# GpSimd's low-half subtraction of a weight block in two instructions of 512 columns

### What is the reference?

```python
h = rms_norm(x, g_mix)
z = h @ w_in                                   # conv GLU, retention, latent attention, gates
y_a = conv_branch(...)                         # causal depthwise conv of 31 taps, LayerNorm, swish, projection
y_b = retention(...) @ w_ret_out
y_c = latent_attention(...) @ w_mla_out        # the sample token also attends to a paged cache of 2048 rows
x = x + (sig(g_a)*y_a + sig(g_b)*y_b + sig(g_c)*y_c) @ w_out
hf = rms_norm(x, g_ffn)
x = x + (silu(hf @ w_gate) * (hf @ w_up)) @ w_down        # 1024 -> 2816 -> 1024
x = x + sigmoid(rms_norm(x, g_ple) @ w_ple_gate) * (p @ w_ple_proj)
```

### What does the change do?

The subtraction of a block, one instruction over 1024 columns, becomes two over 512 columns each (G is 512): first the left half of the block, then the right half. The wait on `w_high` stays ahead of the first, and the signal of `w_split` stands on the second alone. Nothing is moved past another instruction, and no other engine's program changes. The 14 blocks whose low half VectorE makes (L2313) stay as they are. In the changed file the line of both instructions is L590, and lines below are one further.

```diff
                 pool.wait_ge(w_high.s, SPLIT_NO[n] + 1)
-                pool.tensor_tensor(w_lo[n % RAW][:, :], w_raw[n % RAW][:, :], w_hi[SPLIT_NO[n] % HIGH][:, :].bitcast(F32), ALU.subtract)\
-                    .then_inc(w_split.s, 1)
+                for half in (slice(0, G), slice(G, 2 * G)):
+                    ins = pool.tensor_tensor(w_lo[n % RAW][:, half], w_raw[n % RAW][:, half], w_hi[SPLIT_NO[n] % HIGH][:, half].bitcast(F32), ALU.subtract)
+                ins.then_inc(w_split.s, 1)
```

### Where does the old version spend its time?

The page is one execution under the profiler, slowest core; times in us unless marked ns, Lnnn a source line. Parts: engine busy times, 40 slices in busy tenths (PEclk is TensorE's granted clock), DMA queues, the critical chain, the costliest instruction groups (busy, mean ns, idle before and its releaser), DMA issues.

```text
span 1243.2 us, 16222 instructions; the slowest of 8 cores (1232.0 to 1243.2 us)
## 1 busy us (share of the span) xinstructions
PE 1004.6 (81%) x6269; PEld 814.6 (66%) x6269; DVE 747.2 (60%) x1040; ACT 603.0 (49%) x1120; POOL 694.4 (56%) x287
## 2 busy tenths in 40 slices
PE   3967765899878799898898998788887798679865
PEld 3966754789855689898888998675444493322232
DVE  4798699354464454477777014944885665636674
ACT  3622335356455555544554547335567345335554
POOL 3764335049610026757777977357884516747576
PEclk9978897899977899899999999799788788789977
DMA  8743330255410014564444574337784406479873
GB/s 288 229 142 102 104 101 18 68 161 182 151 44 1 1 52 162 160 212 158 158 155 160 172 225 153 102 120 244 230 234 136 135 1 204 150 244 323 297 239 121
DMA packets 55957, 190.64 MB, mean 153 GB/s; under 512 B 8390, under 2 KB 11782, under 8 KB 55240
## 3 DMA queue, kind: packets, MB, share of 16 engines
q1 hardware_dynamic: 52808, 183.00, 46.2%
q0 software_dynamic: 288, 4.72, 1.2%
q10 hardware_dynamic: 2784, 1.89, 0.5%
HBM read 186.51 MB, written 3.07 MB: 152 GB/s over the span
## 4 chain that ended last, share of the span: by engine, by line
PE 35%; DVE 23%; ACT 11%; issue 5%; DMA 4%; POOL 2%; ACTq 0%; DVEq 0%
PE bank L601 7%; PE bank L602 7%; PE bank L603 7%; DVE zt L2197 4%; DMA w_raw<-in_stream 4%; ACT w_hi L1307 4%; DVE zt L2194 3%; PE bank L1024 2%; PE bank L1009 2%; POOL w_lo L589 2%; PE bank L1010 2%; DVE x_sel L2376 1%; ACT et L1315 1%; PE bank L958 1%; DVE zl L2323 1%
## 5 line engine op out<-in xcount | busy, mean ns | idle before, releaser
L589 POOL TENSOR_TENSOR w_lo<-w_raw,w_hi 128x1024 fp32r<-128x1024 f32 x281 | 692.2, 2485 | 528.7 <-ACT w_hi L1307 528.3
L1307 ACT ACTIVATE w_hi<-w_raw 128x1024 fp32r<-128x1024 f32 x295 | 306.6, 1051 | 218.0 <-DMA w_raw<-in_stream 110.9
L601 PE MATMUL bank<-h_hi,w_hi 128*128 128x258 f32 x1032 | 307.6, 298 | 69.0 <-DVE zt L1909 24.7
L602 PE MATMUL bank<-h_lo,w_hi 128*128 128x258 f32 x1032 | 300.4, 291 | 0.0
L603 PE MATMUL bank<-h_hi,w_lo 128*128 128x258 f32 x1032 | 299.3, 290 | 0.0
L601 PEld LDWEIGHTS bank<-h_hi,w_hi 128*128 128x128 f32 x1032 | 203.9, 198 | 77.4 <-issue 37.2
L602 PEld LDWEIGHTS bank<-h_lo,w_hi 128*128 128x128 f32 x1032 | 205.1, 199 | 0.2
L603 PEld LDWEIGHTS bank<-h_hi,w_lo 128*128 128x128 f32 x1032 | 204.7, 198 | 0.0
L1925 DVE SCALAR_TENSOR_TENSOR yconv<-u_ext,vecs,yconv 128x256 f32<-128x256 f32 x124 | 107.1, 913 | 0.6
L1909 DVE TENSOR_TENSOR zt<-bank,rstd 128x258 f32<-128x258 f32 x108 | 42.7, 417 | 62.6 <-PE bank L603 57.4
L1009 PE MATMUL bank<-w_hi,h_halves 128*97 128x512 f32 (+1 forms) x113 | 54.3, 481 | 16.7 <-DVE h_halves L2348 10.0
(11 more groups left out here) (441 smaller groups left out, 1916.5 us busy)
## 6 DMA issues: line engine op xcount, KB each, us to landing
w_raw<-in_stream SPq DMA_DIRECT2D x331, 512.0 KB, 4.4
tab<-in_tab SPq DMA_DIRECT2D x1, 1734.0 KB, 23.1
xT<-in_x SPq DMA_DIRECT2D x1, 1032.0 KB, 5.2
uk<-in_uk SPq DMA_DIRECT2D x2, 512.0 KB, 7.5
uv<-in_uv SPq DMA_DIRECT2D x2, 512.0 KB, 9.2
out_ret_p<-ret_stage ACTq DMA_DIRECT2D x2, 512.0 KB, 6.8
uk_t<-in_ukt SPq DMA_DIRECT2D x2, 512.0 KB, 7.3
out_ckv_o<-ckvT ACTq DMA_DIRECT2D x2, 258.0 KB, 4.2
```

Of the source, the lines that this page charges most:

```text
L589: pool.tensor_tensor(w_lo[n % RAW][:, :], w_raw[n % RAW][:, :], w_hi[SPLIT_NO[n] % HIGH][:, :].bitcast(F32), ALU.subtract)\
L601: a = mm(out, w[0], rhs[0], start=first, stop=False)
L602: mm(out, w[0], rhs[1], start=False, stop=False)
L1307: return A(out, in_, ACT.Copy, **kw)
```

### How long did it take before?

| what | value |
|---|---|
| median of the runs | 1268.6 us (3 runs, 1267.25 to 1268.8) |
| span of the profiled execution, core 5 | 1243.2 us; what lies around the span is the rest to its time, 25.4 us if that is the median |
| spans of the 8 cores | 1232.0 to 1243.2 us |
| mean granted clock of TensorE | 0.889 to 0.899 of full speed |
| busy: TensorE, VectorE, GpSimd, ScalarE | 1004.6, 747.2, 694.4, 603.0 us |

### Did it help?

Faster: a run takes 3.1% less time than it did.

The changed kernel has a median of 1230.87 us (1225.66 to 1248.45, 5 runs) beside 1267.25 us for the kernel before (5 runs). The ratio is 0.9694, with a 95% interval of 0.9668 to 0.9719: 3.1% faster, 38.8 us (the two medians by themselves differ by 36.4). The forecast was 1233, a gain of 35.5.

What follows compares the result with a forecast made beforehand. No single engine bounds the kernel: GpSimd's subtractions hold VectorE instructions on the chain of waits. -18 - 16 - 4 + 2.5 = -35.5 us gives span 1207.7, median 1233 us; own range 1220 to 1252, 8 in 10 from 1214 to 1266.

Steps and rivals of the forecast that it cites:

- The gap between the halves: Step at GpSimd's inner boundary: a held VectorE instruction is let in between the halves; handover costs GpSimd about 0.17 us.
- Rival 1: GpSimd runs through both halves without giving way, so holds last c longer: +11.7 us, 1280 us; chance 0.14.
- both cases worked out for the turn: Wide feed-forward: L2194 catches the first boundary, loop 4.42 us, or misses it, 5.66; both below TensorE's 5.84.
- The fixed cost c: GpSimd's fixed cost for each of 281 added instructions: 0.10 us chosen, between 0.03 and 0.19.
- Rival 3: The instruction's own cost eats a third of the gain: c at 0.28, -25 us, 1244 us; chance 0.10.
- A: Wide feed-forward: the loop of held VectorE instructions shortens until TensorE is the bound; -18 us.
- the restart: Wide feed-forward: TensorE's loss when resuming after a wait, 0.15 us at about 19 of 22 turns, 2.8 us.
- B: Single held VectorE instructions elsewhere on the chain, 22 places counted, shorter holds; -16 us (bounds 0 and -26).
- C: VectorE-full stretch from 57 to 213 us: one more instruction let in between halves in 32 blocks; -4 us.
- D: GpSimd's own blocks on the chain, 9 or 10, each 0.27 us longer by c and one handover; +2.5 us.
- The sign that would have spoken against it: TensorE waiting for `w_lo` at many places where it did not before; no size given.
- the 25.4 us between the profiled span and the median: Whole kernel: median 1268.6 lies 25.4 above the profiled span 1243.2; the same was added to forecast span 1207.7.

Runs made afterwards that it cites:

- e1: Halves only in the 44 blocks of the wide feed-forward, whole blocks elsewhere; 1242.98 us, ratio 0.9812 to the kernel before (an earlier run of it: 1255.85 us, no ratio).
- e2: Halves in all blocks but the 44 of the wide feed-forward; 1246.0 us, ratio 0.9863 to the kernel before.
- e5: Changed kernel with a signal on each half, TensorE waiting only for the half it needs; 1226.64 us, ratio 0.9675 to the kernel before.
- e9: Changed kernel with whole blocks from the narrow ffn_out on, halves before it; 1228.11 us, ratio 0.9712 to the kernel before.
- e0: Both kernels profiled again, nothing edited; the kernel before had a span of 1270.5 us, the changed kernel a median of 1241.16 us.

### Why was the prediction right, and where a size was off?

**The gap between the halves.** This was the step on which the sign hung, and it holds. The second half, with no wait of its own, still gives way: L2198 takes 1402 ns and not 2.5 us, 1407 in e1. Rival 1 is refuted. The Trainium skill, "GPSIMD Engine Reference", section "Instruction dispatch", says that each GpSimd core goes on to its next instruction as soon as its share is done; the prediction took this as leaning to rival 1, and the 1402 ns show that it does not shut VectorE out. As in both cases worked out for the turn, each held instruction waits for one half; a third one, `a_lo`, is now held as well, which costs VectorE but nothing on the chain.

**The fixed cost c.** Forecast 0.10. Two halves with nothing between take 2.49 us against 2.39 for the whole block, so 0.10. A second reading comes from two turns in which GpSimd works without a pause and the same three VectorE instructions are let in: 5.57 us with four instructions and 6.14 with eight, (6.14 - 5.57) / 4 = 0.14. From this the three handovers are 5.57 - 2 x (2.39 + 0.14) = 0.51, 0.17 each, as in the earlier trace rows. Rival 3, with 0.28, is refuted. The same figure is an estimate from the 4497 ns at 2048 columns in the Trainium skill, "GPSIMD Engine Reference", section "Performance versus the Vector engine"; the measured 0.10 to 0.14 decides.

**A, the wide feed-forward: the mechanism right, the size too small.** Forecast 18, measured 20.4 on equal work by the windows; e1 as a whole gives 23.8 (20.9 to 26.7). TensorE became the bound, unbroken, as said. The forecast turn was 5.84 us, from 0.1217 a step; the trace has 0.12 a step, so 48 x 0.12 = 5.76, and 22 x (6.69 - 5.76) = 20.5. The forecast's mean step contained the slow first one after each wait, 0.19 from 561.06 to the row below, and it counted the restart in 19 of the 22 turns only. The 5.57 of the first turns is GpSimd's pace, forecast as 5.66 at most: GpSimd and VectorE close up on TensorE for seven turns and then wait for it, with turns of 6.8 and 4.7 in alternation. The trace of e1 has about 20 in this stretch too, so what lies between that and 23.8 is outside it or noise; e1's interval reaches down to 20.9.

```profile
561.25 0.28 PE L602 MATMUL bank<-h_lo,w_hi 128*128 128x258 f32 x1
```

**B, C and D.** Forecast -17.5 together, measured -17.3 (-12.9 to -21.7) by e2. The parts are not each right. C was forecast at -4. The rows of the first tap and of the instruction behind the last give the stretch: before, from 56.8 to 215.6 + 0.17, 159.0 us; after, from 56.2 to 208.8 + 1.11, 153.7; in e2, from 57.5 to 208.3 + 1.11, 151.9. C is -5 to -7. In e1, with whole blocks there, the stretch is 158.8, as before. The prediction counted one short instruction let in at the inner boundary of each block, 0.13 us net, and two runs bear that out: with 960 and 64 columns (e3) the stretch is 212.0 + 0.17 - 58.8 = 153.4 us, as with halves, and with quarters (e4), which have three inner boundaries, 196.7 + 0.57 - 55.6 = 141.7, some three times the gain. So the boundaries count here and not the length of the pieces; each is worth 0.17 to 0.22 us, and why that is more than 0.13 was not traced to single instructions.

```profile
L1925 DVE SCALAR_TENSOR_TENSOR yconv<-u_ext,vecs,yconv x124: 469/478/2711, 56.8 to 213.0; 128x256 f32<-128x256 f32 x124
L2016 DVE TENSOR_TENSOR yconv<-yconv,small x1: 166/166/166, 215.6 to 215.6; 128x4 f32<-128x4 f32 x1
```

```profile
L1926 DVE SCALAR_TENSOR_TENSOR yconv<-u_ext,vecs,yconv x124: 470/478/1602, 56.2 to 207.3; 128x256 f32<-128x256 f32 x124
L2017 DVE TENSOR_TENSOR yconv<-yconv,small x1: 1107/1107/1107, 208.8 to 208.8; 128x4 f32<-128x4 f32 x1
```

```profile
L1926 DVE SCALAR_TENSOR_TENSOR yconv<-u_ext,vecs,yconv x124: 464/478/1606, 57.5 to 206.8; 128x256 f32<-128x256 f32 x124
L2017 DVE TENSOR_TENSOR yconv<-yconv,small x1: 1109/1109/1109, 208.3 to 208.3; 128x4 f32<-128x4 f32 x1
```

```profile
L1926 DVE SCALAR_TENSOR_TENSOR yconv<-u_ext,vecs,yconv x124: 469/479/2572, 58.8 to 209.6; 128x256 f32<-128x256 f32 x124
L2017 DVE TENSOR_TENSOR yconv<-yconv,small x1: 168/168/168, 212.0 to 212.0; 128x4 f32<-128x4 f32 x1
```

```profile
L1926 DVE SCALAR_TENSOR_TENSOR yconv<-u_ext,vecs,yconv x124: 469/842/961, 55.6 to 195.9; 128x256 f32<-128x256 f32 x124
L2017 DVE TENSOR_TENSOR yconv<-yconv,small x1: 568/568/568, 196.7 to 196.7; 128x4 f32<-128x4 f32 x1
```

That leaves -10 to -12 for B and D, forecast -13.5. That the three came out so close together is partly luck: C was put too low by 1 to 3 us, and B with D too high by as much. Single holds did become shorter by about half a block, for instance `mix_n` from 2728 to 1638 ns; how much of that D takes back, no run told apart.

```profile
L2590 DVE TENSOR_TENSOR mix_n<-mix_n,zn 33x512 f32<-33x512 f32 x4 | 10.9, 2728 | 0.1
```

```profile
L2591 DVE TENSOR_TENSOR mix_n<-mix_n,zn 33x512 f32<-33x512 f32 x4 | 6.6, 1638 | 0.1
```

**The sign that would have spoken against it** was partly there: TensorE waits for `w_lo` in the narrow layer for 21.1 us in 21 places, 12.0 in 13 before. e5 made these waits somewhat shorter and e9 took the halves away at the end, and neither moved the time by an amount that can be told. That this wait takes the place of others is likely, and not shown.

**From span to median.** The prediction put the 25.4 us between the profiled span and the median around the span. The later executions show what lies around it: 1225.66 us for a slowest span of 1223.9, so 1.8. The rest goes with the clock: the first profile of before ran at 0.893, and an execution of 1266.09 us had its slowest core, 1264.3 us, at 0.848. The sum could be carried over to the median all the same, since it is a difference; but the prediction did not ask whether its terms hang on the clock, and A does: a turn wins 0.9 to 1.0 us at a granted clock of 1.00 and 0.35 at 0.81 (e0). The prediction took the 1.00 of the stretch in the earlier trace rows for granted, and the profiled execution of the change happened to have it too.

### What carries over to other kernels?

Where two engines hold each other off, look at the instruction that is held and not at the one that holds: an engine with 2% of the chain cost some 39 us through the others. Cut the long instruction until the held ones are no longer the last wait in the stretch, and stop where the cutting engine itself becomes the bound: two pieces gave 3.1%, four gave 1.7%. Where several held instructions follow each other, in the loop of the feed-forward and among the taps, the number of boundaries counts more than the length of the pieces. So the best number of pieces can differ from stage to stage: quarters were the best among the taps and worse than halves in the feed-forward. No run tried quarters among the taps alone.

### What did the runs show of the hardware that had not been expected?

- A GpSimd instruction of 64 columns has a mean record of 458 ns, beside 2322 for 960 columns, so even a very short one lets VectorE in (e3).
- GpSimd at quarters is full for a whole stretch, 125.00 of 125.00 us, although the same subtraction in whole blocks keeps it busy 108.25 of 147.19.
- The span goes with the mean granted clock: before, 1243.2 us at 0.893 and 1270.5 at 0.832; after, 1202.2 at 0.890 and 1223.9 at 0.863. What makes the clock differ from one execution to the next, no run told.
